# Sample and mixing parts in one block, with branch weights, merge additions and x turns moved

**Profile.** How to read it: one execution, slowest core, us unless ns; L and a number is a source line. 1 busy time by engine, 2 the same in 40 slices (tenths; PEclk the granted TensorE clock), 3 DMA queues, 4 the chain that set the end, 5 groups by cost and what they waited for, 6 DMA issues and landing times.

```text
span 1326.9 us, 26253 instructions; the slowest of 8 cores (1312.7 to 1326.9 us)
## 1 busy us (share of the span) xinstructions
PE 1141.7 (86%) x7999; PEld 620.9 (47%) x7999; DVE 743.2 (56%) x1564; ACT 554.7 (42%) x1173; POOL 459.7 (35%) x643
## 2 busy tenths in 40 slices
PE   2598979989996575099999987899999999999997
PEld 1255746645554333044544443455555555444443
DVE  0175747868885633022556555566666666546565
ACT  0265535536666323021555554555555555310000
POOL 2243553353341477034655555332232221000000
PEclk8698989989997687599999998999999999999999
DMA  9833392172000779999623341457556333233321
GB/s 135 126 55 67 102 162 69 62 105 36 16 14 26 142 133 134 119 189 156 125 72 88 88 117 64 57 68 90 68 66 78 33 34 32 96 107 111 112 88 56
DMA packets 144361, 116.02 MB, mean 87 GB/s; under 512 B 62774, under 2 KB 128738, under 8 KB 144162
## 3 DMA queue, kind: packets, MB, share of 16 engines
q0 software_dynamic: 104880, 56.02, 34.4%
q1 hardware_dynamic: 39346, 58.32, 13.9%
HBM read 140.04 MB, written 30.27 MB: 128 GB/s over the span
## 4 chain that ended last, share of the span: by engine, by line
PE 50%; DVE 2%; DMA 2%; issue 1%; ACT 1%; POOL 1%; DVEq 0%; ACTq 0%; POOLq 0%
PE psum L1677 23%; PE psum L1694 12%; PE psum L1580 8%; PE psum L1609 4%; PE psum L1592 2%; DMA arena<-cb 2%; PE psum L1597 1%; DVE arena L1853 1%; ACT arena L1753 0%; PE psum L1641 0%; PE psum L1619 0%; POOL arena L1517 0%; ACT L1743 0%; POOL arena L1520 0%; DVE arena L1826 0%
## 5 line engine op out<-in xcount | busy, mean ns | idle before, releaser
L1677 PE MATMUL psum<-arena 128*128 128x424 bf16 (+1 forms) x1760 | 316.2, 343 | 1.7 <-DVE arena L1881 1.1
L1677 PEld LDWEIGHTS psum<-arena 128*128 128x128 bf16 x1760 | 172.3, 98 | 144.9 <-issue 4.2
L650 PE MATMUL psum<-arena 128*128 128x512 bf16 (+3 forms) x952 | 203.8, 365 | 20.3 <-DMA arena<-wN 10.0
L1694 PE MATMUL psum<-arena 128*128 128x512 bf16 (+1 forms) x748 | 162.0, 379 | 3.8 <-DVE arena L1881 2.7
L820 ACT ACTIVATE arena<-psum,arena 128x256 bf16<-128x256 f32 (+1 forms) x320 | 115.9, 446 | 110.8 <-DVE arena L736 60.5
L603 POOL TENSOR_TENSOR arena<-arena 128x512 bf16<-128x512 f32 (+3 forms) x85 | 93.8, 1107 | 188.3 <-DVE arena L760 147.2
L1580 PE MATMUL psum<-arena 128*128 128x512 bf16 (+1 forms) x640 | 125.0, 350 | 31.7 <-PEq L951 30.0
L650 PEld LDWEIGHTS psum<-arena 128*128 128x128 bf16 (+1 forms) x952 | 103.3, 118 | 93.5 <-issue 35.5
L1819 DVE TENSOR_TENSOR arena<-psum,arena 128x512 f32<-128x512 f32 (+1 forms) x80 | 44.2, 593 | 143.9 <-PE psum L1592 102.7
L1894 DVE SCALAR_TENSOR_TENSOR arena<-arena 128x424 f32<-128x424 f32 (+1 forms) x110 | 70.9, 644 | 96.0 <-ACT arena L1798 78.8
L1694 PEld LDWEIGHTS psum<-arena 128*128 128x128 bf16 (+1 forms) x748 | 73.5, 99 | 91.7 <-issue 4.8
(11 more groups left out here) (202 smaller groups left out, 1641.8 us busy)
## 6 DMA issues: line engine op xcount, KB each, us to landing
arena<-cb POOLq DMA_DIRECT2D x64, 256.0 KB, 13.2
arena<-wup POOLq DMA_DIRECT2D x44, 256.0 KB, 5.1
arena<-xp SPq DMA_DIRECT2D x16, 512.0 KB, 5.4
h_scr<-arena SPq DMA_DIRECT2D x16, 512.0 KB, 2.6
arena<-h_scr SPq DMA_DIRECT2D x16, 512.0 KB, 4.0
y_p<-arena SPq DMA_DIRECT2D x16, 512.0 KB, 2.6
o_scr<-arena SPq DMA_DIRECT2D x48, 132.0 KB, 1.8
arena<-o_scr SPq DMA_DIRECT2D x16, 396.0 KB, 6.5
```

The costliest lines, as they stand in the source:

```text
L650: ins = pe.matmul(w_bank(key, nn, 0, 0, n), jb["x"](kc), jb["W"][:, kc, c0:c0 + nn], start=(kc == 0), stop=(kc == 7))
L1677: ins = pe.matmul(bank(PB[c % 4] + part, TT_), wu[j % 3][:, kc, part * 128:(part + 1) * 128], hT[:, kc, t0:t0 + TT_], start=(kc == 0), sto ...
L1694: ins = pe.matmul(bank(b0 + hf, 512, 0, 0, n), gT[:, j, s0:s0 + n], Wd[:, j, hf * 512:(hf + 1) * 512], start=(j == 0), stop=(j == NJ - 1))
```

**Starting point.**

| what | us or share |
| --- | --- |
| time, median of 3 | 1329.84 |
| profiled execution, its time | 1328.42 |
| span of the slowest core | 1326.9 |
| PE, DVE, ACT, POOL busy | 86%, 56%, 42%, 35% |
| largest lines of the chain of waits | L1677 23%, L1694 12%, L1580 8% |

**Computes.**

```python
def _combine_groups(outs, lses):                 # the three dilated groups, merged
    o = jnp.stack(outs)
    wts = jax.nn.softmax(jnp.stack(lses), axis=0)
    ob = jnp.sum(wts[..., None] * o.astype(jnp.float32), axis=0).astype(o.dtype)
    return ob.reshape(ob.shape[0], ob.shape[1], B_SLOTS * HEAD_DIM)

def _merge(oa, ob, ga, gb, w_br_a, w_br_b, w_o):
    m = jax.nn.sigmoid(ga) * (oa @ w_br_a) + jax.nn.sigmoid(gb) * (ob @ w_br_b)
    return m @ w_o

# prompt: oa = banded attention (window 128), outs = three dilated groups (1, 4, 16)
# sample: the same against the caches, 128 sequences of 4 new tokens
h = _layernorm(ALPHA * x + mix, ln1_g, ln1_b)
u, v = jnp.split(h @ w_up, 2, axis=-1)
a = sum((conv_w[j] * ext[:, j:j + t] for j in range(CONV_W)), conv_b)
f = (jax.nn.gelu(a, approximate=False) * v) @ w_down
return _layernorm(ALPHA * h + f, ln2_g, ln2_b), ext[:, t:]
```

**Change tried.** The two last parts become functions that return one list per engine, and one block runs them in order. What the block's end had kept apart is now kept apart by waits of its own. The branch weights Wbra and Wbrb change places with the value tables VA and V0: the weights are loaded ahead of the merge, the tables after the second pair. The two additions of the merge go from GpSimd to VectorE, where the pair of unit u stands at u + 6. In the front, x blocks are turned in other jobs, and the two dilated projection weights are loaded after blocks 3 and 5 in place of 2 and 3. Places of the channel mixer's buffers follow. The diff is shown without changes of indentation.

```diff
         A.at(K.OFF_P2T)
-        K.Wbra = A.alloc([4, D], BF16)
-        K.Wbrb = A.alloc([2, D], BF16)
+        K.VA = A.alloc([NS, 128], BF16)
+        K.V0 = A.alloc([NS, 256], BF16)
...
         A.at(K.OFF_V)
-        K.VA = A.alloc([NS, 128], BF16)
-        K.V0 = A.alloc([NS, 256], BF16)
+        K.Wbra = A.alloc([4, D], BF16)
+        K.Wbrb = A.alloc([2, D], BF16)
...
         front(K)
-        attn_sample(K)
-        mix_ffn(K)
+        sample, mixing = attn_sample(K), mix_ffn(K)
+        with nc.Block() as block:
+            @block.sync
+            def _(sp):
+                sample[0](sp)
+                mixing[0](sp)
...
+            @block.tensor
+            def _(pe):
+                sample[2](pe)
+                mixing[2](pe)
...
-    x_at = {0: [1, 2, 3], 1: [4, 5], 2: [6, 7], 3: [8, 9], 4: [10, 11], 5: [12, 13], 6: [14, 15, 16]}
+    x_at = {0: [1, 2, 3], 1: [4], 2: [5], 3: [6, 7], 4: [8, 9, 10], 5: [11, 12, 13], 6: [14, 15, 16]}
...
                     if kind == "X" and a + 2 < NB + 1:
                         load_x(a + 2)
-                        if a in (2, 3):
-                            load_w(a + 1)
+                        if a in (3, 5):
+                            load_w((a + 3) // 2)
...
 # sample part, SyncE
         for m in range(NB // 2):
             if m >= 2:
-                sp.wait_ge(o_ob, m - 1)
+                sp.wait_ge(v_ob, 2 * (m - 1))
...
 # sample part, GpSimd: behind the two loads of Wg0
+        pool.dma_start(out=K.Wbra[:, :, :], in_=I["wbra"].rearrange("(kc p) n -> p kc n", p=128)).then_inc(K.d_wbr, 16)
+        pool.dma_start(out=K.Wbrb[:, :, :], in_=I["wbrb"].rearrange("(kc p) n -> p kc n", p=128)).then_inc(K.d_wbr, 16)
...
 # merge(m), GpSimd
             pool.tensor_tensor(out=oh[:, :, :, 0:64], in0=oh[:, :, :, 0:64], in1=gw[m % 2][:, :, :].unsqueeze(3).to_broadcast([128, 6, 4, 64]), op=MUL).then_inc(o_g, 1)
-            pool.wait_ge(o_g, 2 * m + 1)
-            pool.tensor_tensor(out=ob_[:, :, 0, :, 0:64], in0=ob_[:, :, 0, :, 0:64], in1=ob_[:, :, 1, :, 0:64], op=ADD).then_inc(o_g, 1)
-            pool.wait_ge(o_g, 2 * m + 2)
-            if m >= 2:
-                pool.wait_ge(p_kt, use[("M", m - 2)] + 1)
-            pool.tensor_tensor(out=ob[m % 2][:, :, :].rearrange("p b (h d) -> p b h d", d=64), in0=ob_[:, :, 0, :, 0:64], in1=ob_[:, :, 2, :, 0:64], op=ADD).then_inc(o_ob, 1)
...
         for m in range(NB // 2):
             merge(m)
             for i in behind.get(m, ()):
                 load_k(i)
+            if m == 1:
+                pool.wait_ge(p_sc, U_0)
+                pool.dma_start(out=VA[:, :, :], in_=I["ca"].rearrange("n m c -> m n c")[:, :, 128:256]).then_inc(d_va, 16)
+                pool.dma_start(out=V0[:, :, :], in_=I["cb1"].rearrange("n m c -> m n c")[:, :, 256:512]).then_inc(d_va, 16)
-        pool.dma_start(out=VA[:, :, :], in_=I["ca"].rearrange("n m c -> m n c")[:, :, 128:256]).then_inc(d_va, 16)
-        pool.dma_start(out=V0[:, :, :], in_=I["cb1"].rearrange("n m c -> m n c")[:, :, 256:512]).then_inc(d_va, 16)
...
-            if n == 0:
-                pool.wait_ge(p_sc, U_2)
-                pool.dma_start(out=K.Wbra[:, :, :], in_=I["wbra"].rearrange("(kc p) n -> p kc n", p=128)).then_inc(K.d_wbr, 16)
-                pool.dma_start(out=K.Wbrb[:, :, :], in_=I["wbrb"].rearrange("(kc p) n -> p kc n", p=128)).then_inc(K.d_wbr, 16)
...
 # sample part, VectorE
+        def group_add(m):
+            ob_ = Om[m % 2][:, :, 0:260].rearrange("p (b g) (h d) -> p b g h d", g=3, d=65)
+            dve.wait_ge(o_g, m + 1)
+            dve.tensor_tensor(out=ob_[:, :, 0, :, 0:64], in0=ob_[:, :, 0, :, 0:64], in1=ob_[:, :, 1, :, 0:64], op=ADD).then_inc(v_ob, 1)
+            dve.wait_ge(v_ob, 2 * m + 1)
+            if m >= 2:
+                dve.wait_ge(p_kt, use[("M", m - 2)] + 1)
+            dve.tensor_tensor(out=ob[m % 2][:, :, :].rearrange("p b (h d) -> p b h d", d=64), in0=ob_[:, :, 0, :, 0:64], in1=ob_[:, :, 2, :, 0:64], op=ADD).then_inc(v_ob, 1)
...
             if u % 4 == 2 and (u - 2) // 4 < NB // 2:
                 group_sum((u - 2) // 4)
+            if u % 4 == 2 and 0 <= (u - 6) // 4 < NB // 2:
+                group_add((u - 6) // 4)
...
 # mixing part, SyncE: ahead of its first loads (gcol, xs)
+        sp.wait_ge(K.p_pt, 4)
...
 # mixing part, GpSimd: ahead of the loads of Wg[1] and Wo
+        pool.wait_ge(K.p_sc, K.U_2)
+        pool.wait_ge(K.v_ob, NB)
+        pool.wait_ge(K.v_pB, 1)
+        pool.wait_ge(K.a_pB, 1)
...
 # mixing part, TensorE: ahead of the sample's new values
+                pe.wait_ge(K.v_pt, 2)
+                pe.wait_ge(K.a_pt, 2)
```

More of the change, by code:

```diff
@@ L207, in build, with _ @@
         front(K)
-        attn_sample(K)
-        mix_ffn(K)
+        sample, mixing = attn_sample(K), mix_ffn(K)
[4 more added lines that the diff above has]
+                mixing[0](sp)
+            @block.gpsimd
+            def _(pool):
+                sample[1](pool)
+                mixing[1](pool)
+            @block.tensor
+            def _(pe):
+                sample[2](pe)
+                mixing[2](pe)
+            @block.vector
+            def _(dve):
+                sample[3](dve)
+                mixing[3](dve)
+            @block.scalar
+            def _(act):
+                sample[4](act)
+                mixing[4](act)
     return nc
@@ new lines, in attn_sample, with sync @@
+    K.p_pt, K.v_pt, K.a_pt, K.p_sc, K.U_2, K.v_pB, K.a_pB, K.v_ob = p_pt, v_pt, a_pt, p_sc, U_2, v_pB, a_pB, v_ob
+    def sync(sp):
+        for q in range(4):
+            sp.wait_ge(K.d_os[q], 16 * 12)
+        for m in range(NB // 2):
+            if m >= 2:
+                sp.wait_ge(v_ob, 2 * (m - 1))
+            for i in range(2):
+                b = 2 * m + i
+                sp.dma_start(out=Om[m % 2][:, 3 * i:3 * i + 3, :], in_=K.o_scr.rearrange("g n x -> n g x")[b * 128:(b + 1) * 128, :, :]).then_inc(d_om[m % 2], 16)
@@ new lines, in tensor, with k_loaded, turned, turn @@
+    def tensor(pe):
+        def k_loaded(u):
+            g, ns = uses[u]
+            if g == "A":
+                pe.wait_ge(d_ka, 16)
+            elif g == "g0":
+                pe.wait_ge(d_k0, 16)
+            else:
+                i = ns[0] + (NS if g == "g2" else 0)
+                if i < NX1:
+                    pe.wait_ge(K.d_kx, 16 * NX1)
+                else:
+                    pe.wait_ge(d_kd[(i - NX1) % KR], 16 * ((i - NX1) // KR + 1))
+        def turned(x):
+            eng, n = emptied[x]
+            pe.wait_ge(v_kt if eng == "V" else a_kt, n)
+        def turn(u):
+            g, ns = uses[u]
+            x = use[("K", u)]
+            k_loaded(u)
+            if x >= 2:
+                turned(x - 2)
+            tb = bank_bf(6 + x % 2)
+            for s in range(8):
@@ L1032, in turned @@
[L1032 to L1052, removed]
@@ L1093, in _ @@
-            turn(0)
-            turn(1)
-            pe.wait_ge(d_m, 32)
-            pe.wait_ge(o_qs, 10)
-            pe.wait_ge(a_qs, 10)
-            pe.wait_ge(v_qs, 10)
-            for pc in range(4, 10):
-                pe.matmul(s_new(pc), idb[:, :], MC[:, 128:192] if pc < 6 else MN, start=True, stop=True)
-                ins = pe.matmul(s_new(pc), Qd[:, pc, :],
-                                QS[:, kch[pc], :], start=False, stop=True, skip_group_check=True)
-            ins.then_inc(p_new, 1)
@@ L1105, in _ @@
-            score(0)
-            for pc in range(4):
-                ins = pe.matmul(s_A(pc, 64, 128), Qd[:, pc, :], QS[:, kch[pc], :], start=False, stop=True, skip_group_check=True)
-            ins.then_inc(p_new, 1)
[L1109 to L1113, removed]
-            score(U_2 - 1)
-            pe.wait_ge(v_pA, 1)
-            turned(NT_ - 2)
-            for pc in range(4):
-                pe.transpose(bank_bf(6)[:, pc * 256:pc * 256 + 128], Pab[:, pc, 0:128], idb[:, :])
-                ins = pe.transpose(bank_bf(6)[0:64, pc * 256 + 128:pc * 256 + 256], Pab[:, pc, 128:192], idb[:, :])
@@ new lines, in turn, with turn_m @@
+                    src = key_place(i)[:, s // 2, (s % 2) * 128:(s % 2) * 128 + 128]
+                ins = pe.transpose(tb[:, s * 128:(s + 1) * 128], src, idb[:, :])
+            ins.then_inc(p_kt, 1)
+        def turn_m(m):
+            x = use[("M", m)]
+            pe.wait_ge(v_ob, 2 * m + 2)
+            turned(x - 2)
+            for c in range(2):
+                for i in range(2):
+                    ins = pe.transpose(bank_bf(6 + x % 2)[:, (2 * c + i) * 128:(2 * c + i + 1) * 128], ob[m % 2][:, i, c * 128:(c + 1) * 128], idb[:, :])
+            ins.then_inc(p_kt, 1)
@@ new lines, in score @@
+        def score(u):
+            g, ns = uses[u]
+            turned(use[("K", u)])
+            if u == 0:
+                for h in range(2):
+                    pe.matmul(bank(2 + h, 384), idb[:, :], MC.unsqueeze(1).to_broadcast([128, 2, 192]), start=True, stop=True)
+            if u == U_A:
```

(267 more changed lines are left out.)

1108 lines of the change are left out of this document (434 added, 674 removed).

**Estimate beforehand.** The prediction took transfers to bound the work around the block's end, so the gain was the DMA engines' idle time: 1329.84 - 18 (one block, early loads) - 8 (front), the merge's loss mostly swallowed, about 1304 us, range 1289 to 1320.

**After the run.** The edit saved 0.62% of the run time.

The changed kernel takes 1319.7 us against 1328.64 us before (medians of 8 runs each, taken side by side): ratio 0.9938, 95% interval 0.9922 to 0.9954, some 8 us less.

A forecast was written before the change was run, and what follows sets the result against it.

The forecast's parts named there:

- 18 us from one block with loads moved ahead: Sample-to-mixing boundary: 3 MB of loads move into idle DMA time, 11 us from 460 to 500 us and some 7 us around the block's end.
- 8 us from the front: Front: TensorE waits 20.6 us for x, 10.5 us for a block queued behind a projection weight; loading it first saves 8 us.
- 10 to 20 us, most of which the removed wait swallows, since transfers meanwhile go on.: Merge: additions on VectorE cost 10 to 20 us over six pairs, mostly absorbed by the removed block-end wait; nothing subtracted.
- about 3.5 us after the next pair's weights: Merge: a buffer comes free about 3.5 us after the next pair's weights, then its load takes 10 us from release to use.
- TensorE can start its gates about 30 us sooner: Sample-to-mixing boundary: the 30.0 us standstill behind the block's end goes, but TensorE cannot outrun the transfers of the values.
- The way to the other side: Merge period 5 us longer for six pairs, plus 19 us for 3 MB: 49 us against 30.0 and 8, giving about 1341 us.

**Why the prediction was wrong.**

The forecast was 1304 us, range 1289 to 1320, as 18 us from one block with loads moved ahead, 8 us from the front, and nothing net lost by the merge, whose two additions go from GpSimd to VectorE. The median, 1319.7 us, lies at the range's upper edge, but the change of 8 us is far from the forecast 26.

**Main cause.** The change carries some 29 us of gain, and the new place of the merge's additions takes 21 of them back. With the additions returned to GpSimd and all else as changed, the kernel took 1299.63 us, ratio 0.9781 against 0.9938. Where the additions now stand, a pair's buffer comes free later, and so the next load into it starts later: VectorE waits 41.7 us for the pair loads in place of 21.3, and TensorE waits behind VectorE.

**The step that failed: "10 to 20 us, most of which the removed wait swallows, since transfers meanwhile go on."** The forecast saw the lengthening, and its way was right: on VectorE four units later, a pair's buffer comes free only behind the next pair's weights, so the loads of the two buffers follow each other instead of overlapping. Its size was not far off either. With the additions put ahead of the next weights, still on VectorE, the time from the first pair's weights to the eighth's fell by 17.3 us (median of the cores; 22.5 us on the slowest), near the top of the forecast 10 to 20. What failed is the swallowing. With that one move the stretch from TensorE's first work in the sample part to its first gate, where the mixing part starts, became 20.4 us shorter, and the ratio fell from 0.9938 to 0.9768, which is 23 us: the delay had reached the end whole, where the sum had put it at nothing.

What I had left out is that the 3 MB moved ahead had already used up the wait that was to swallow it. In the changed kernel TensorE's gates wait 1.4 us for weights, and from 530 to 562 us the DMA engines are 0.69 busy (0.97 before). With the 3 MB loaded late such a wait does exist: there the first gate came 93.9 us after the start of the sample part, against 121.0 us with the front's change alone, but what follows that gate lasted 28 us longer (790.6 against 762.5 us). So I counted the same idle time twice, once as the room for the early loads, and once as a cushion for the merge. This last reading is argued from these kernels: the additions on VectorE with the loads late were not run.

**What the lengthening is made of.** From the first pair's weights to the last pair's it was 64.9 us before and 98.1 us in the changed kernel, 33 us more on the slowest core and 27.7 us by the median of the cores. With only the order of additions and sum exchanged, so that GpSimd's product of the next pair cannot start beside the additions, the pairs closed by 14.0 us (median 8.8) and the kernel took 1306.04 us, 0.0105 less. Two things go together there: the second addition takes 2.99 us beside the product and 0.69 us away from it, and it starts 1.0 us sooner because the sum no longer stands ahead; by these lengths some two thirds, an estimate, are the held addition. The forecast had a buffer come free about 3.5 us after the next pair's weights and the load take 10 us from there to use; measured in one period, the load was issued 5.95 us after the weights and the next weights began 8.6 us behind that. Another 8.5 us of the 33 are the place behind the next weights. The remaining 10.7 us (median 10.5) are the 3 MB in the way of the pair loads, and they vanish when those loads go back (pairs 64.4 us, with the additions on GpSimd). For the held addition the Trainium skill has a rule: its page "SBUF — State Buffer", section "Who interferes with whom", says that a VectorE instruction with two inputs in SBUF contends with a GpSimd instruction that reads SBUF, and that the one that comes second is blocked until the other ends. The trace agrees that it is held: the second addition begins at 507.75, inside the product's 507.12 to 510.21, and ends at 510.74, about half a microsecond behind it. It does not always agree on who comes second: one of the seven held additions on this core begins at 477.81, before the product's 478.08, and is held all the same, until 481.41, 0.56 us behind the product's end; GpSimd's spans are rough, so that order is not certain.

**The 18 us for one block and the early loads** were about right, as a pair. The front's change alone gave a ratio of 0.9888; with the one block and the loads left late it was 0.9896, and with the early loads added (and the additions on GpSimd) 0.9781. That makes 0.0107, 14 us, for both. But the division is not what "TensorE can start its gates about 30 us sooner" suggests: the one block alone brought nothing that shows (0.9896 against 0.9888), since TensorE then waits 20.8 us for branch weights and 11.3 us for gate weights. The gain came with the early loads, and they paid although they slowed the pairs by 11.6 us. Whether they would pay without the one block is not shown.

**The 8 us for the front** were too few: the front's change alone brought 15 us (1315.42 us, ratio 0.9888). The wait that the forecast went by, TensorE's for x, falls by 6.7 us in the changed kernel, from 20.6 to 13.9, the longest one from 10.5 to 5.0; beside it TensorE's granted clock from 30 to 66 us rises from 0.64 to 0.86 of full speed. With the 10.5 us wait before them, eight matmuls (53.36 us) took 3.62 us in the kernel before; in the changed one, which works on from 37 to 52 us, eight of the same size took 1.89 us. Those are the lower and the upper of its two levels, 1.2 and 2.4 GHz. I had counted the wait and not the slow matmuls behind it; how the 15 us divide between the two no run separates.

**The way to the other side** in the forecast, a merge period longer by 5 us and 3 MB in the way of the pair loads, did happen: the mean period grew by 4.7 us, from 9.3 to 14.0 us. It did not turn the sign, because the other parts brought 29 us, and the early loads' own delay of 10.7 us is within that sum.

**What to carry to other kernels.**

Where two buffers alternate, the last reader of a buffer belongs ahead of the wait for the next one in an engine's list, or the two loads run one behind the other; here a shorter instruction on a faster engine did not make up for its place. Where transfers fill the wait at a block's end, removing the block's end alone moves the wait and does not end it: here the one block without the early loads gained nothing, and with them 14 us. And idle time of the queues can be spent once: by the account above, a gap that is given to early loads no longer hides a delay ahead of it.

**What the runs showed of the hardware.**

The addition of 128x512 elements took 1.27 us on GpSimd and 0.69 us on VectorE alone, yet 2.99 us on VectorE while GpSimd multiplied 128x1536 elements; that product, too, took longer, 3.09 us against 2.76 us. Put ahead of the product, the addition was back at 0.69 us and the product at 2.76 us. So the faster engine was the slower place for this work, and the 2.3 us of difference are not visible as a wait: the profile shows the addition as busy. The product is lengthened only where it starts while the first addition still runs (507.12, before that addition's end at 507.58); where it started after it, at 478.08, it took 2.77 us.
